# Encoder layer on 8 cores: the query latent made with stationary weights and normed later, and eleven matmuls on zeros at the start

**Trace summary.** One profiled execution on the slowest core, in us unless ns is written; L12 is line 12 of the kernel. 1 busy time (PEld: TensorE's weight loads), 2 busy tenths in 40 slices (PEclk: granted clock), 3 DMA queues, 4 the chain that ended last, 5 costly groups with the idle time before them and its releaser, 6 DMA issues. The chain is left out here.

```text
span 500.9 us, 7394 instructions; the slowest of 8 cores (498.2 to 500.9 us)
## 1 busy us (share of the span) xinstructions
PE 478.2 (95%) x2918; PEld 406.1 (81%) x2918; DVE 335.3 (67%) x406; ACT 268.0 (53%) x462; POOL 111.4 (22%) x79
## 2 busy tenths in 40 slices
PE   0999999999999999999989999999999999999996
PEld 0687787888899955545445999999999999999996
DVE  2470688825353438899984556666999987676765
ACT  3596542412214579888875021353666666555553
POOL 0000220000000144879793410031322222000000
PEclk9999999999999999999998899999999999999999
DMA  8999711202051200000002910307986998888801
GB/s 201 317 299 263 215 44 41 94 1 84 1 136 75 90 1 0 1 1 2 1 0 58 302 75 2 127 1 237 299 275 209 288 288 260 265 248 266 236 33 52
DMA packets 19226, 67.48 MB, mean 135 GB/s; under 512 B 2583, under 2 KB 3543, under 8 KB 18936
## 3 DMA queue, kind: packets, MB, share of 16 engines
q1 hardware_dynamic: 19192, 67.01, 43.6%
HBM read 66.35 MB, written 0.66 MB: 134 GB/s over the span
## 5 line engine op out<-in xcount | busy, mean ns | idle before, releaser
L1477 DVE TENSOR_TENSOR wsl<-ring,wsh 128x1024 fp32r<-128x1024 f32 x69 | 90.7, 1337 | 22.6 <-ACT wsh L1239 22.4
L1239 ACT ACTIVATE wsh<-ring 128x1024 fp32r<-128x1024 f32 x69 | 72.8, 1057 | 36.5 <-PE ps L911 36.5
L910 PE MATMUL ps<-xwp,wsh 128*128 128x320 f32 x256 | 66.4, 347 | 0.0
L910 PE MATMUL ps<-hidp,wsh 128*128 128x320 f32 x256 | 66.1, 346 | 0.0
L559 PE MATMUL ps<-XH,wh 128*128 128x512 f32 (+1 forms) x192 | 51.0, 375 | 12.2 <-ACT wh L1068 11.4
L911 PE MATMUL ps<-xwp,wsl 128*128 128x160 f32 x256 | 60.4, 236 | 0.0
L911 PE MATMUL ps<-hidp,wsl 128*128 128x160 f32 x256 | 60.4, 236 | 0.0
L1402 POOL TENSOR_TENSOR Y<-Y,prod 128x512 f32<-128x512 f32 (+1 forms) x30 | 48.7, 1638 | 19.9 <-DVE prod L1477 18.4
L559 PEld LDWEIGHTS ps<-XH,wh 128*128 128x128 f32 x192 | 32.6, 192 | 21.1 <-issue 14.2
L911 PEld LDWEIGHTS ps<-xwp,wsl 128*128 128x128 f32 x256 | 48.9, 191 | 0.0
L559 PE MATMUL ps<-XL,wh 128*128 128x512 f32 (+1 forms) x192 | 48.9, 363 | 0.0
(11 more groups left out here) (241 smaller groups left out, 969.1 us busy)
## 6 DMA issues: line engine op xcount, KB each, us to landing
ring<-ring SPq DMA_DIRECT2D x81, 512.0 KB, 5.9
xraw<-xT SPq DMA_DIRECT2D x8, 640.0 KB, 12.0
xtok<-xtok SPq DMA_DIRECT2D x10, 512.0 KB, 8.5
ring<-wz SPq DMA_DIRECT2D x8, 512.0 KB, 9.0
early<-ring SPq DMA_DIRECT2D x3, 512.0 KB, 6.3
wql<-wql SPq DMA_DIRECT2D x1, 1024.0 KB, 5.9
plew<-plew SPq DMA_DIRECT2D x1, 1024.0 KB, 14.2
fmask<-mask SPq DMA_DIRECT2D x2, 384.0 KB, 12.2
```

The costliest lines, as they stand in the source:

```text
L910: mm(out, cols(wsh[i % SPLIT], k, P), moving, start=k0 + k == 0, stop=k0 + k == last)
L1239: fn(wsh[i % SPLIT][:, :], raw_tile(r)[:, :], ACT.Copy).then_inc(ws_hi, 1)
L1477: return V_.tensor_tensor(out, a, b, op)
```

**Starting point.**

| | us |
|---|---|
| median of 3 runs | 507.89 (507.37 to 508.42) |
| profiled execution, its own time | 502.72 |
| its span, slowest core (core 2) | 500.9 |
| PE busy | 478.2 (95%) |
| PEld busy | 406.1 (81%) |
| DVE busy | 335.3 (67%) |
| ACT busy | 268.0 (53%) |
| POOL busy | 111.4 (22%) |
| PE's longest single wait, for the first `wh` | 11.4 |
| granted TensorE clock, mean of core 2 | 0.991 |

**Task.**

```python
xn = rmsnorm(x, attn_norm_w)
proj = xn @ w_in                       # Hyena streams, q_lat (256), kv_lat (128), k_rope (32)
q = (rmsnorm(q_lat, q_a_norm_w) @ w_q_b).reshape(B, L, 8, 96)
q = rmsnorm(q, q_norm_w)               # per head; then rotary on the last 32 columns
...
def rmsnorm(x, w):
    return x * rsqrt(mean(x * x, -1) + 1e-6) * w
```

**Change tried.** The query latent is made transposed: `wql` is the stationary operand and the core's 160 columns of `xow` move, into one bank, where before the columns were stationary and `wql` moved, once for the 128 and once for the 32 tokens. Its copy out applies `q_a` alone. The sums of squares come from four matmuls of the squares with a column of ones; the factor of the norm (with the token's own input norm `rxot`) is applied in ScalarE's copy of the queries, `qf`. The transposes of `qlat` and its two scalings on VectorE are gone; the sums, the mean and the power move from step 0 to step 1 of the loop, and VectorE's `gate_sides` from step 1 to step 0. In addition TensorE runs eleven matmuls of a 128x128 block of zeros with 320 moving columns of zeros into bank 7 as its first work, after a memset of `warm` on GpSimd.

```diff
@@ -168,6 +168,7 @@
         raw = [at(f"raw{s}", T, X0 + 5248 + 5120 * s) for s in range(2)]
         fmask = at("fmask", LAGS, X0 + 15488)
         kvb = [at(f"kvb{s}", KVR, 208256 + 640 * s) for s in range(2)]
+        warm = at("warm", 2 * KVR, 208256)
 
 
         KT = at("KT", NH * T, 8192, parts=QK)
@@ -197,11 +198,10 @@
         x0u = at("x0u", CT * XO, 65536)
         x0c = at("x0c", CT * (XO - 2), 53248)
         qlT = at("qlT", 2 * TO, 55840)
-        qlat = at("qlat", 2 * QL, 79872)
         wqb = at("wqb", 2 * NH * QK, R0)
         qf = [at(f"qf{s}", NH * QK, R0 + 8192 + 3072 * s) for s in range(2)]
         qsq = at("qsq", NH * QK, R0 + 4096 * 6)
-        qlsq = at("qlsq", QL, 57344)
+        qlsq = at("qlsq", 2 * TO, 79872)
         qrope = at("qrope", 2 * NH * ROPE, R0 + 4096 * 7)
         qT = at("qT", NH * TO, X0 + 15360, parts=QK)
         o = at("o", CT * TO, 53248)
@@ -328,8 +328,8 @@
         xow_ready, x0_ev, inv_mm, yg_done, ysq_done, sum_mm, mix_ready = [
             sem(n) for n in ("xow_ready", "x0_ev", "inv_mm", "yg_done",
                              "ysq_done", "sum_mm", "mix_ready")]
-        ql_mm, ql_ev, ql_sq, ql_ms, ql_pow, ql_norm, qlt_mm, qlt_ev, qp_mm, q_ev, q_sq, q_red, q_step, qf_done, qtr_mm, qt_ev = [
-            sem(n) for n in ("ql_mm", "ql_ev", "ql_sq", "ql_ms", "ql_pow", "ql_norm", "qlt_mm", "qlt_ev", "qp_mm", "q_ev",
+        ql_mm, ql_sq, ql_ms, ql_pow, ql_norm, qlt_mm, qlt_ev, qp_mm, q_ev, q_sq, q_red, q_step, qf_done, qtr_mm, qt_ev = [
+            sem(n) for n in ("ql_mm", "ql_sq", "ql_ms", "ql_pow", "ql_norm", "qlt_mm", "qlt_ev", "qp_mm", "q_ev",
                              "q_sq", "q_red", "q_step", "qf_done", "qtr_mm", "qt_ev")]
 
         s_mm, s_col, s_mxt, s_max, s_diag, s_sub, s_exp, av_mm, o_rec, o_ev = [
@@ -561,6 +561,12 @@
                 if last:
                     ins.then_inc(pz_mm, 1)
 
+            def warm_up():
+
+                pe.wait_ge(const_ready, 2)
+                for n in range(11):
+                    mm(bank(7, 2 * KVR), warm[:, 0:P], warm[:, :], start=True, stop=True)
+
             def shared_first(aside):
 
                 for k in range(KD):
@@ -642,7 +648,8 @@
                     pe.wait_ge(kvn_ready, 2)
 
                     pe.wait_ge(x0_ev, 8)
-                    pe.wait_ge(ql_ev, 1)
+                    pe.wait_ge(ql_sq, 1)
+                    pe.wait_ge(qlt_ev, 2)
                 else:
                     pe.wait_ge(v_ev, t)
                     pe.wait_ge(k_ev, t)
@@ -677,7 +684,7 @@
                     if t:
                         pe.wait_ge(kt_ev, 2 * t)
                     else:
-                        pe.wait_ge(ql_ev, 2)
+                        pe.wait_ge(ql_ms, 2)
                 for h in range(4):
                     ins = nc.tensor.transpose(cols(bank(7), h, P)[0:QK, :], cols(kf[t % 2], 4 * g + h, QK), ident[:, :])
                 ins.then_inc(ktr_mm, 1)
@@ -688,7 +695,6 @@
                     pe.wait_ge(prod_done, 2 * s)
                 else:
                     pe.wait_ge(x0_ev, 8)
-                    pe.wait_ge(qlt_ev, 2)
                 z = cols(ZT, Z_OF[s], HW)
                 mm(bank(3), fcos, z, start=True, stop=True)
                 mm(bank(4), fsin, z, start=True, stop=True).then_inc(z_mm, 1)
@@ -710,11 +716,11 @@
                 pe.wait_ge(wql_in, 16)
 
                 pe.wait_ge(zt_ev, 3 * CT)
-                for s, (a, n) in enumerate(((0, OP), (OP, OS))):
+                for m in range(2):
                     for k in range(KD):
-                        ins = mm(bank(6 + s, QL)[0:n, :], cols(xow, k, XO)[:, a:a + n], cols(wql, k, QL),
-                                 start=k == 0, stop=k == KD - 1)
-                    ins.then_inc(ql_mm, 1)
+                        ins = mm(cols(bank(6), m, TO), wql[:, k * QL + m * P:k * QL + m * P + P], cols(xow, k, XO)[:, 0:TO],
+                                 start=m == 0 and k == 0, stop=k == KD - 1, skip_group_check=True)
+                ins.then_inc(ql_mm, 1)
 
             def inverse():
 
@@ -730,13 +736,13 @@
                     if c % 2:
                         ins.then_inc(inv_mm, 1)
 
-            def turn_query_latent():
-
-                pe.wait_ge(ql_norm, 2)
+            def query_latent_sums():
+
+                pe.wait_ge(ql_sq, 1)
                 for s, (a, n) in enumerate(((0, OP), (OP, OS))):
                     for k in range(2):
-                        ins = nc.tensor.transpose(bank(3)[:, k * TO + a:k * TO + a + n],
-                                                  qlat[0:n, s * QL + k * P:s * QL + k * P + P], ident[0:n, 0:n])
+                        ins = mm(bank(7)[0:n, s:s + 1], qlsq[:, k * TO + a:k * TO + a + n], ones[:, 0:1],
+                                 start=s == 0 and k == 0, stop=k == 1, skip_group_check=True)
                 ins.then_inc(qlt_mm, 1)
 
             def queries(s):
@@ -961,6 +967,7 @@
                             ins = split_part(r, G_MLP2 + j // 3, j % 3, hidden_pair, (k,), KD * q, 4 * KD - 1)
                         ins.then_inc(ring_used, 1)
 
+            warm_up()
             shared_first({0: lambda: (filter_layer(0, 0), filter_layer(0, 1)), 1: lambda: filter_layer(0, 2)})
             shared(2, {0: lambda: (filter_layer(1, 0), filter_layer(1, 1)), 1: lambda: filter_layer(1, 2),
                        4: lambda: spread_rx(0), 6: lambda: spread_rx(1)})
@@ -988,7 +995,7 @@
                 if 2 <= n <= TT + 1:
                     turn_keys(n - 2, 0)
                 if n == 1:
-                    turn_query_latent()
+                    query_latent_sums()
                 if seg_at(n) is not None:
                     z_spectrum(seg_at(n))
                 if 2 <= n <= TT + 1:
@@ -1187,25 +1194,18 @@
                        scale=par("conv", 4 * c + 1)).then_inc(conv_mid, 1)
 
             def query_latent_out():
-                for s, n in enumerate((OP, OS)):
-                    act.wait_ge(ql_mm, s + 1)
-                    fn(cols(qlat, s, QL)[0:n, :], bank(6 + s, QL)[0:n, :], ACT.Identity, scale=rxot[0:n, s:s + 1]).then_inc(ql_ev, 1)
-                    act.wait_ge(ql_ev, s + 1)
-                    if s:
-                        act.wait_ge(ql_sq, s)
-                    fn(qlsq[0:n, :], cols(qlat, s, QL)[0:n, :], ACT.Square, accum_out=qss[0:n, s:s + 1]).then_inc(ql_sq, 1)
-
-            def query_latent_turned():
-                act.wait_ge(qlt_mm, 1)
+                act.wait_ge(ql_mm, 1)
+                fn(qlsq[:, :], bank(6, 2 * TO), ACT.Square).then_inc(ql_sq, 1)
                 for k in range(2):
-                    fn(cols(qlT, k, TO), cols(bank(3), k, TO), ACT.Identity, scale=par("q_a", k)).then_inc(qlt_ev, 1)
+                    fn(cols(qlT, k, TO), cols(bank(6), k, TO), ACT.Identity, scale=par("q_a", k)).then_inc(qlt_ev, 1)
 
             def query_squares(s):
                 n = (OP, OS)[s]
                 act.wait_ge(qp_mm, s + 1)
-                fn(qf[s][0:n, :], ps[0:n, 5 * BANK:5 * BANK + NH * QK], ACT.Copy).then_inc(q_ev, 1)
+                act.wait_ge(ql_norm, s + 1)
+                fn(qf[s][0:n, :], ps[0:n, 5 * BANK:5 * BANK + NH * QK], ACT.Identity, scale=qr[0:n, s:s + 1]).then_inc(q_ev, 1)
                 if s:
-                    act.wait_ge(q_red, s)
+                    act.wait_ge(q_red, s + 2)
                 act.wait_ge(q_ev, s + 1)
                 fn(qsq[0:n, :], qf[s][0:n, :], ACT.Square).then_inc(q_sq, 1)
 
@@ -1313,8 +1313,6 @@
                     values_out(n)
                 if 1 <= n <= TT:
                     key_nope(n - 1)
-                if n == 1:
-                    query_latent_turned()
                 if 2 <= n <= TT + 1:
                     keys_out(n - 2, 1)
                 if n in QUERIES_AT:
@@ -1418,6 +1416,7 @@
                     ALU.subtract).then_inc(h_lo, 1)
 
             G.memset(half[:, :], -0.5).then_inc(const_ready, 1)
+            G.memset(warm[:, :], 0.0).then_inc(const_ready, 1)
 
             pool.wait_ge(const_ready, 1)
             pool.wait_ge(ms_ready, 1)
@@ -1430,18 +1429,19 @@
             pool.wait_ge(rms_ready, 2)
 
             pool.wait_ge(ring_used, R_X0 + CT)
-            pool.wait_ge(ql_mm, 2)
+            pool.wait_ge(ql_mm, 1)
             for v in (VP, VS):
                 G.memset(v.rearrange("p (n g d) -> p n g d", g=3, d=VD)[:, :, 1, :], 1.0).then_inc(v_ones, 1)
             for part in range(2):
                 G.memset(Y[part][:, :], 0.0).then_inc(v_ones, 1)
-            for s, n in enumerate((OP, OS)):
-                pool.wait_ge(ql_ms, s + 1)
-                power(qr[0:n, s:s + 1], qms[0:n, s:s + 1], half[0:n, 0:1], ql_pow)
             for n in range(NB + 1):
                 if 1 <= n <= TT:
                     pool.wait_ge(kms_ready, n)
                     power(cols(rk, n - 1, NH), cols(kss, n - 1, NH), half[:, 0:NH], rk_ready)
+                if n == 1:
+                    for s, rows in enumerate((OP, OS)):
```

(22 more changed lines are left out.)

**After the run.** Faster: a run takes 0.64% less time than it did.

| | before | after |
|---|---|---|
| median, us | 507.77 (507.2 to 508.42, 6 runs) | 504.08 (502.59 to 506.0, 6 runs) |
| ratio, 95% interval | | 0.9936 (0.9922 to 0.9951) |
| profiled execution, its own time | 502.72 | 503.96 |
| its span, slowest core | 500.9 (core 2) | 501.4 (core 0) |
| PE busy | 478.2 (95%) | 485.9 (97%) |

The change saves 3.7 us of 507.8. The two profiled executions alone would say the opposite (502.72 and 503.96): the one of before is 5 us faster than that kernel's median here.

The account below looks back on a forecast made before the run. The prediction took TensorE to bound the kernel at both places. From 507.9 us it took 2.1 us for the zeros and 2.7 us for the query latent, giving 503.1 us, range 501.6 to 505.4.

Parts of the forecast that it names:

- TensorE bounds the kernel at both places: Kernel start and query latent: TensorE busy 95% of the span, chain of waits mostly through it; VectorE has slack there.
- Latent: 32 records at the gate streams' rate, 4.4 us, saving 2.7: Query latent on TensorE: 32 records of 160 columns, priced from the gate streams, take 4.4 instead of 7.1 us.
- The four transposes against four tiny matmuls, a draw: TensorE's work on the query latent: four transposes become four tiny matmuls, with no time gained or lost.
- The new wait ahead of the first keys ends just in time: Before the first keys: the wait for three ScalarE copies should end just in time behind the filter block; no size given.
- The zeros save five groups at 0.49 us, of which 2.1 us remain: Kernel start: zeros raise TensorE's rate, saving 2.4 us; VectorE's first low halves and filter tables' arrival leave 2.1 us.
- The way to the other side, zeros that don't hold their rate and a stall of VectorE: Start and step 2: rate lost across the pause, VectorE stalled some 4 us; about 509 us; chance of slower 0.03.

**Why the prediction was right about the sum and wrong about one of its two terms.**

The main cause of the measured 3.7 us (507.8 to 504.1, ratio 0.9936, interval 0.9922 to 0.9951) is the query latent's matmuls: with `wql` stationary and the 160 token columns moving they take 4.35 us instead of 7.12, and the kernel with that part of the change alone measured 500.16 against 503.05 us, ratio 0.9946 (0.9932 to 0.996). The remaining 1 us lies within the intervals and isn't explained. The forecast was 503.1 us, from 2.7 us for the latent and 2.1 us for the zeros. With the zeros at nothing the sum would have been 505.1 us; that 504.1 was measured, nearer to the forecast, is in part luck.

- **TensorE bounds the kernel at both places.** Held. From the gate streams on, every core of the changed kernel keeps the 2.7 us until the late, clock-dependent stretches: gate streams to first filter block 15.0 us instead of 17.7, first filter block to sample scores 94.9 or 94.3 us in both.
- **Latent: 32 records at the gate streams' rate, 4.4 us, saving 2.7.** Held, 4.35 us. It took no model: the gate streams' 64 records of 164 columns in 9.11 us, the same operation at nearly the same moving width, had the price.
- **The four transposes against four tiny matmuls, a draw.** Held within 0.1 us: 0.65 us from the first of the new matmuls (184.32) to the next block (184.97) against 0.55 us (188.39 to 188.94).
- **The new wait ahead of the first keys ends just in time.** Held: ScalarE's three copies ran from 176.59 to 177.59 and the keys' matmuls began at 177.74, behind the filter block. VectorE's chain of sums, power and scale in step 1 ended at 186.86 and nothing on TensorE waited for it.
- **The zeros save five groups at 0.49 us, of which 2.1 us remain.** This is the step that failed. The zeros fitted in, and the first real groups (three matmuls, 1280 columns) did speed up, from 1.07 to about 0.6 us. But the arrival of the filter tables, which with VectorE's low halves was put at 0.3 us, takes back more: TensorE now waits 0.4 to 1.7 us for them on most cores, and on the middle core the tables' matmuls start 1.3 us earlier (16.73 to 15.43), not 2.1. And of the slowest core, which is the metric, nothing is left: the kernel with the zeros alone measured 503.65 against 503.05 us, ratio 1.0007 (0.9987 to 1.0027). The prediction asked whether the rate survives the pause before the real work and answered it once, for all cores. It is a chance that every core takes: in three traces of kernels with eleven zeros, 8 of 24 cores fell back to a granted clock of 0.50 (1.2 GHz) behind a pause of 1.0 to 2.2 us, seven of them for 3.4 us and one for 6.8, which at half the clock costs 1.7 or 3.4 us. The kernel with such pauses filled by more zeros had no core with a mean clock of 0.988 or less, the mark of an early fall on top of the late ones (0 of 48, against 26 of 96 for the changed kernel), and took 499.89 us where the changed kernel took 501.37 (ratios 0.9935 and 0.9964). That isn't clear of the kernel with the latent's part alone and no zeros, 0.9946 (0.9932 to 0.996).
- **The way to the other side, zeros that don't hold their rate and a stall of VectorE.** Its first half came true on a third of the cores; its second, which had to outweigh 2.7 us, didn't occur.

The Trainium skill, page "TensorE: Matmul & The Clock Gate", section "Part 1: The HAM clock gate", has it that "the default state is throttled, and activity releases the throttle". The traces agree: groups of 1280 columns at 1.07 us after idleness, at 0.58 us behind the zeros.

Why the first comparison gave 3.7 us, when the same changed kernel, run again beside the experiments, gained 1.8 us (501.37 against 502.93, ratio 0.9964, 0.9946 to 0.9982), isn't settled. The two intervals overlap only between 0.9946 and 0.9951, which is where the latent alone lies. One difference is known: in the first comparison's trace all eight cores of the changed kernel had stretches at a granted clock of 0.81, which none of the five traces of the experiments has, and its six executions show mean clocks of 0.973 to 0.991. In that trace the middle core's gate streams start at 162.1 us, later than in the trace of the kernel before (161.7), while the same kernel without such stretches had them at 160.3. Whether the kernel before had such stretches in its timed runs of 507.8 us, no run shows.

**What to carry to other kernels.**

Price a swap of stationary and moving operand by the moving columns, with a row of the same type from the same trace; where TensorE has no idle time, the difference reaches the end whole. Matmuls on zeros that raise the clock are worth only as much as the arrival of the next real input allows, and the quicker engine runs into new pauses: look at what TensorE will wait for next. Keeping it busy through that too took the falls away here, but gave no gain that is clear of the kernel without any zeros. On eight cores count the unlucky core, not the middle one: a gain of 1 us on the mean core that gives each core one chance in three to five of losing 1.7 us or more is no gain in the slowest of eight.

**What the runs showed of the hardware.**

- The granted clock falls to 0.50 behind pauses of 1.0 to 2.2 us on some cores and not on others with the same pause: 1.52, 1.63 and 1.65 us ahead of the first real matmul left it at 1.00, 1.33 and 1.86 us didn't. In the kernel with filled pauses, whose longest pause there was 1.27 us, none of the eight cores fell ahead of 256 us.
- The record of the granted clock reads 1.00 from the start of the kernel before, where groups at 1.07 us show the 1.2 GHz level; it shows changes only after the first rise. The first level has to be read from the matmuls' spacing.
- Another level, 0.81, held on all eight cores in the first comparison's trace: for 8 us (cores 0 to 3) and 15 us (cores 4 to 7) of the first dense stage, between 28 and 46 us, and for 12 to 15 us between 328 and 352 us. Changed kernel, core 4, first in the first comparison and then beside the experiments:

```profile
32.00:36.00 4.00, 4.00 (x21) 3.46 (x20) 1.65 (x2) 4.00 (x8) 0.00 (x0) 0.81 0.96 300
...
332.00:336.00 4.00, 4.00 (x26) 4.00 (x26) 4.00 (x6) 0.91 (x1) 0.93 (x2) 0.81 0.00 0
```

```profile
32.00:36.00 4.00, 4.00 (x22) 3.42 (x21) 2.73 (x3) 4.00 (x7) 0.00 (x0) 1.00 0.88 262
...
332.00:336.00 4.00, 4.00 (x32) 4.00 (x31) 3.91 (x5) 0.00 (x0) 0.02 (x1) 1.00 0.00 0
```

The Trainium skill's page "TensorE: Matmul & The Clock Gate", section "Part 1: The HAM clock gate", describes a peak-current limit of 13/16 of the clock (0.81) that takes a whole die once three of its cores run dense matmuls. The level and its reach over all cores agree with the first comparison's trace; in the five traces of the experiments, on two chips, the same all-core load ran without it, and there the measurement decides. The kernel before took 507.8 us in the first comparison and 503 beside the experiments, which would fit such stretches there as well, but its only trace shows none.
